# Gate and up units of a split-precision feed-forward: two 256-column matmuls on one weight slice become one of 512 columns

## The edit

g_hi and g_lo become the two halves of one tensor. In the loops of feed-forwards 1 to 3, each w_hi slice of a gate or up unit meets both halves in one matmul of 512 columns, which fills a PSUM bank of its own per unit; w_lo with g_hi is added to the first half. Blocks alternate between the bank pairs mx and gu. ScalarE copies the second halves (w_hi times g_lo) of both units to tmp, VectorE adds them to the first halves and then scales by rstd in a second instruction. On ScalarE the next weight rounding moves ahead of silu, on VectorE the next weight split moves ahead of the hidden product. Blocks 0 and 1, the tails, feed-forward 0 and all down units stay as they are.

```diff
@@ -97,8 +97,8 @@
         w_hi = sb("w_hi", [P, RING, D], F32R)
         w_lo = sb("w_lo", [P, RING, D], F32R)
         x = sb("x", [P, KB, SEQ])
-        g_hi = sb("g_hi", [P, KB, SEQ], F32R)
-        g_lo = sb("g_lo", [P, KB, SEQ], F32R)
+        g_both = sb("g", [P, 2, KB, SEQ], F32R)
+        g_hi, g_lo = g_both[:, 0], g_both[:, 1]
         h_hi = sb("h_hi", [P, 2, SEQ], F32R)
         h_lo = sb("h_lo", [P, 2, SEQ], F32R)
         tmp = sb("tmp", [P, 2, 4, SEQ])
@@ -185,6 +185,7 @@
         root_ready = sem("root_ready")
         acc_ready = sem("acc_ready")
         gu_scaled, silu_ready, h_ready = sem("gu_scaled"), sem("silu_ready"), sem("h_ready")
+        low_copied, gu_summed = sem("low_copied"), sem("gu_summed")
         hhi_ready, hlo_ready = sem("hhi_ready"), sem("hlo_ready")
         const_ready, eps_ready = sem("const_ready"), sem("eps_ready")
         par_ready, par_act, par_dve = sem("par_ready"), sem("par_act"), sem("par_dve")
@@ -355,19 +356,23 @@
                     f0 = NF * n + 2 + m
                     for k in range(3):
                         if k == 1:
+                            act.wait_ge(unit_done, 3 * BODY * i + (g0 + 2))
+                            act.wait_ge(hlo_ready, BODY * i + (f0 - 1))
+                            act.activation(tmp[:, m % 2, 2:4, :], (mx, gu)[m % 2][:, :, SEQ:2 * SEQ],
+                                           ACT.Copy).then_inc(low_copied, 1)
+                        n0 = g0 + k + RING
+                        if not isinstance(i, int) or n0 + 3 * BODY * i < UNITS:
+                            act.wait_ge(raw_in[n0 % RAW], (16 * 3 * BODY // RAW) * i + 16 * (n0 // RAW + 1))
+                            act.wait_ge(unit_done, 3 * BODY * i + (g0 + k + 1))
+                            act.activation(w_hi[:, n0 % RING, :], raw[:, n0 % RAW, :],
+                                           ACT.Copy).then_inc(hi_ready, 1)
+                        if k == 1:
                             act.wait_ge(gu_scaled, BODY * i + (f0 + 1))
                             act.activation(tmp[:, m % 2, 2, :], tmp[:, m % 2, 0, :],
                                            ACT.Silu).then_inc(silu_ready, 1)
                             act.wait_ge(h_ready, BODY * i + (f0 + 1))
                             act.activation(h_hi[:, m % 2, :], tmp[:, m % 2, 3, :],
                                            ACT.Copy).then_inc(hhi_ready, 1)
-                        n0 = g0 + k + RING
-                        if isinstance(i, int) and n0 + 3 * BODY * i >= UNITS:
-                            continue
-                        act.wait_ge(raw_in[n0 % RAW], (16 * 3 * BODY // RAW) * i + 16 * (n0 // RAW + 1))
-                        act.wait_ge(unit_done, 3 * BODY * i + (g0 + k + 1))
-                        act.activation(w_hi[:, n0 % RING, :], raw[:, n0 % RAW, :],
-                                       ACT.Copy).then_inc(hi_ready, 1)
 
             def ffn_loop(n, first, last):
                 with act.Fori(first, last) as i:
@@ -668,6 +673,15 @@
                 hidden(1, NF * n + 2)
                 split_after(g + 1)
 
+            def sum_gu(m, n_wide, n_f):
+
+                dve.wait_ge(low_copied, n_wide)
+                dve.tensor_tensor(tmp[:, m, 0:2, :], (mx, gu)[m][:, :, 0:SEQ], tmp[:, m, 2:4, :],
+                                  ALU.add).then_inc(gu_summed, 1)
+                dve.wait_ge(gu_summed, n_wide)
+                dve.tensor_tensor(tmp[:, m, 0:2, :], tmp[:, m, 0:2, :],
+                                  rstd[:, :].unsqueeze(1).broadcast_to([P, 2, SEQ]), ALU.mult).then_inc(gu_scaled, 1)
+
             def ffn_turn(n, i):
 
                 base = FFN_BASE[n]
@@ -676,15 +690,15 @@
                     f1 = BODY * i + (NF * n + 2 + m + 1)
                     for k in (-1, 0, 1):
                         if k == 1:
-                            scale_gu(m % 2, 3 * BODY * i + (g0 + 2))
+                            sum_gu(m % 2, BODY * i + (BODY * TURNS * (n - 1) + m + 1), f1)
+                        n0 = g0 + k + RING
+                        if not isinstance(i, int) or n0 + 3 * BODY * i < UNITS:
+                            dve.wait_ge(hi_ready, 3 * BODY * i + (n0 + 1))
+                            dve.tensor_tensor(w_lo[:, n0 % RING, :], raw[:, n0 % RAW, :],
+                                              w_hi[:, n0 % RING, :].bitcast(F32),
+                                              ALU.subtract).then_inc(lo_ready, 1)
+                        if k == 1:
                             hidden(m % 2, f1)
-                        n0 = g0 + k + RING
-                        if isinstance(i, int) and n0 + 3 * BODY * i >= UNITS:
-                            continue
-                        dve.wait_ge(hi_ready, 3 * BODY * i + (n0 + 1))
-                        dve.tensor_tensor(w_lo[:, n0 % RING, :], raw[:, n0 % RAW, :],
-                                          w_hi[:, n0 % RING, :].bitcast(F32),
-                                          ALU.subtract).then_inc(lo_ready, 1)
 
             def ffn_loop(n, first, last):
                 with dve.Fori(first, last) as i:
@@ -1002,6 +1016,16 @@
                                  kb == 0, kb == KB - 1)
                 last.then_inc(unit_done, 1)
 
+            def wide_unit(bank, s):
+
+                for kb in range(KB):
+                    cols = slice(P * kb, P * kb + P)
+                    pe.matmul(bank.rearrange("p (r t) -> p r t", r=2), w_hi[:, s, cols], g_both[:, :, kb, :],
+                              start=kb == 0, stop=False, skip_group_check=True)
+                    last = pe.matmul(bank[:, 0:SEQ], w_lo[:, s, cols], g_hi[:, kb, :], start=False, stop=kb == KB - 1,
+                                     skip_group_check=True)
+                last.then_inc(unit_done, 1)
+
             def two_units(bank, n, ready, first, hi, lo, kbs=range(KB)):
 
                 for kb in kbs:
@@ -1032,7 +1056,7 @@
             def ffn_first(n, norm_index):
 
                 if n:
-                    pe.wait_ge(gu_scaled, NF * n - 1)
+                    pe.wait_ge(gu_scaled, NF * n)
                 if n == 1:
                     pe.wait_ge(mix_read, KB - 1)
                 if n == 3:
@@ -1079,9 +1103,9 @@
                         f0 = NF * n + 2 + m
                         pe.wait_ge(gu_scaled, BODY * i + (f0 - 1))
                         pe.wait_ge(lo_ready, 3 * BODY * i + (g0 + 1))
-                        column_unit(gu[:, m % 2, 0:SEQ], g0 % RING)
+                        wide_unit((mx, gu)[m % 2][:, 0, :], g0 % RING)
                         pe.wait_ge(lo_ready, 3 * BODY * i + (g0 + 2))
-                        column_unit(gu[:, m % 2, SEQ:2 * SEQ], (g0 + 1) % RING)
+                        wide_unit((mx, gu)[m % 2][:, 1, :], (g0 + 1) % RING)
                         pe.wait_ge(lo_ready, 3 * BODY * i + (g0 + 3))
                         pe.wait_ge(hlo_ready, BODY * i + f0)
                         down_unit((g0 + 2) % RING, (m + 1) % 2)
```

## The computation

```python
def swiglu_ffn(h, w_in, w_out):
    gate, up = jnp.split(h @ w_in, 2, axis=-1)      # w_in (1024, 2 * 2816)
    return (jax.nn.silu(gate) * up) @ w_out         # w_out (2816, 1024)

def reference(x, ...):
    h = x
    for layer in range(2):
        h = h + 0.5 * swiglu_ffn(rms_norm(h, ffn1_norm[layer]), ffn1_w_in[layer], ffn1_w_out[layer])
        h = h + mixer(rms_norm(h, mix_norm[layer]))  # S5, then stick-breaking attention
        h = h + 0.5 * swiglu_ffn(rms_norm(h, ffn2_norm[layer]), ffn2_w_in[layer], ffn2_w_out[layer])
    return rms_norm(h, final_norm)
```

## The kernel as it stood

| | |
|---|---|
| median of 3 runs | 1069.37 us |
| profiled execution | 1067.29 us, span 1065.6 us, granted TensorE clock 0.992 |
| TensorE matmuls (PE) | 1021.0 us busy, 96%, 8580 instructions |
| VectorE (DVE) | 727.7 us busy, 68% |
| ScalarE (ACT) | 546.3 us busy, 51% |
| DMA | 160 GB/s read over the span |
| waits of TensorE from 560 to 735 us and from 900 to 1060 us | none listed |
| longest wait group of TensorE, in the first 250 us | 12.3 us for h_lo, 6 times, at most 2.8 us |
| ScalarE rounding of a 128x1024 unit (L369) | 1049 ns each, x177 |
| VectorE split of a 128x1024 unit (L685) | 1224 ns each, x178 |
| ScalarE silu on 128x256 (L359) | 417 ns each |
| VectorE scaling of gate and up, 128x512 from PSUM (L635) | 690 ns each, x88 |

### Its profile

The page is one execution under the profiler, slowest core; times in us unless marked ns, Lnnn a source line. Parts: engine busy times, 40 slices in busy tenths (PEclk is TensorE's granted clock), DMA queues, the critical chain, the costliest instruction groups (busy, mean ns, idle before and its releaser), DMA issues.

```text
span 1065.6 us, 21840 instructions
## 1 busy us (share of the span) xinstructions
PE 1021.0 (96%) x8580; PEld 1001.3 (94%) x8580; DVE 727.7 (68%) x853; ACT 546.3 (51%) x768; POOL 149.5 (14%) x162
## 2 busy tenths in 40 slices
PE   6998999998879999999999999999999999999997
PEld 6998999998879999999999999999899899999996
DVE  5899957876977665655586555557666586665565
ACT  6434446457526544444465444446489765444443
POOL 4875470210320100000010000001000010000000
PEclk9999999999999999999999999999999999999999
DMA  6644536444016455555545555554543156555551
GB/s 220 207 150 139 176 108 208 144 157 141 1 40 217 151 191 188 188 180 185 182 138 201 186 186 180 185 184 140 199 149 119 49 187 210 177 178 183 189 186 53
DMA packets 48887, 171.81 MB, mean 161 GB/s; under 512 B 6080, under 2 KB 6080, under 8 KB 48832
## 3 DMA queue, kind: packets, MB, share of 16 engines
q1 hardware_dynamic: 48688, 170.99, 48.3%
q10 hardware_dynamic: 144, 0.03, 0.0%
HBM read 169.95 MB, written 1.05 MB: 160 GB/s over the span
## 4 chain that ended last, share of the span: by engine, by line
PE 75%; DVE 15%; issue 5%; ACT 3%; DMA 2%; POOL 0%; SPq 0%; DVEq 0%; ACTq 0%; POOLq 0%
PE gu L994 16%; PE gu L995 16%; PE gu L996 16%; PE acc L994 7%; PE acc L995 7%; PE acc L996 7%; DVE w_lo L626 4%; DVE g_lo L702 1%; DMA raw<-wstream_dram 1%; ACT w_hi L308 1%; DVE s_memory L740 1%; ACT s_memory L455 1%; DVE h_lo L648 1%; DVE tmp L635 1%; DVE tmp L831 1%
## 5 line engine op out<-in xcount | busy, mean ns | idle before, releaser
L994 PE MATMUL gu<-g_hi,w_hi 128*128 128x256 f32 x1536 | 438.2, 285 | 6.0 <-DVE g_lo L702 2.8
L995 PE MATMUL gu<-g_lo,w_hi 128*128 128x256 f32 x1536 | 434.6, 283 | 0.0
L996 PE MATMUL gu<-g_hi,w_lo 128*128 128x256 f32 x1536 | 434.5, 283 | 0.0
L994 PEld LDWEIGHTS gu<-g_hi,w_hi 128*128 128x128 f32 x1536 | 294.6, 192 | 8.4 <-DVE w_lo L947 3.1
L995 PEld LDWEIGHTS gu<-g_lo,w_hi 128*128 128x128 f32 x1536 | 294.7, 192 | 0.1
L996 PEld LDWEIGHTS gu<-g_hi,w_lo 128*128 128x128 f32 x1536 | 294.6, 192 | 0.0
L685 DVE TENSOR_TENSOR w_lo<-raw,w_hi 128x1024 fp32r<-128x1024 f32 x178 | 213.3, 1224 | 104.3 <-ACT w_hi L369 104.3
L369 ACT ACTIVATE w_hi<-raw 128x1024 fp32r<-128x1024 f32 x177 | 180.2, 1049 | 98.4 <-PE gu L996 92.6
L626 DVE TENSOR_TENSOR w_lo<-raw,w_hi 128x1024 fp32r<-128x1024 f32 x140 | 180.8, 1306 | 51.6 <-ACT w_hi L308 51.2
L994 PE MATMUL acc<-h_hi,w_hi 128*128 128x256 f32 x704 | 201.9, 287 | 12.3 <-DVE h_lo L648 12.3
L996 PE MATMUL acc<-h_hi,w_lo 128*128 128x256 f32 x704 | 200.6, 285 | 0.0
(11 more groups left out here) (224 smaller groups left out, 1156.0 us busy)
## 6 DMA issues: line engine op xcount, KB each, us to landing
raw<-wstream_dram SPq DMA_DIRECT2D x318, 512.0 KB, 4.1
raw<-wstream_dram SPq DMA_DIRECT2D x4, 256.0 KB, 5.2
x<-x_in_dram SPq DMA_DIRECT2D x4, 256.0 KB, 6.1
out_dram<-g_out SPq DMA_DIRECT2D x4, 256.0 KB, 2.4
s_memory<-b_re_dram SPq DMA_DIRECT2D x1, 256.0 KB, 4.1
s_memory<-b_im_dram SPq DMA_DIRECT2D x1, 256.0 KB, 4.6
s_memory<-c_re_dram SPq DMA_DIRECT2D x1, 256.0 KB, 4.8
s_memory<-c_im_dram SPq DMA_DIRECT2D x1, 256.0 KB, 4.7
```

What stands on the lines that cost most here:

```text
L994: pe.matmul(dst, a, hi, start=start, stop=False, skip_group_check=check)
L995: pe.matmul(dst, a, lo, start=False, stop=False, skip_group_check=check)
L996: return pe.matmul(dst, b_, hi, start=False, stop=stop, skip_group_check=check)
```

## Measured

About level: a run takes 0.29% less time than it did.

Over 20 runs each the changed kernel took 1066.32 us (median) and the kernel before 1068.74 us: ratio 0.9971, 95% interval 0.9962 to 0.9981. The change is a gain, but one of 2.4 us and not of the 6.9 us forecast.

What follows compares the result with a forecast made beforehand. The prediction took TensorE to bound the loops of the last three feed-forwards. A gain of 12.8 us less 5.9 us given back in the tails made 6.9 us net, so 1062.5 us, range 1057.5 to 1067.

Steps and rivals of the forecast that it cites:

- What bounds the loops: Loops of the last three feed-forwards: TensorE sets the pace, and the added ScalarE and VectorE work makes nothing wait.
- What a merged pair gains: Gate and up units in the loops: a pair falls from 0.240 to 0.227 us; 960 pairs give 12.8 us.
- The way named as the strongest against it: Wide matmuls: reading g as separated halves costs 0.025 us more each, 24 us, about 1086 us; slower overall had chance 0.05.
- The tails: Behind the three loops: longer chain to h_lo costs 1.5 us, plus 0.7 us split delay in the first two; 5.9 us.
- the first term: Loops: the gain of 12.8 us from 960 pairs of 256-column matmuls becoming single ones of 512 columns.
- the second: Three tails: 1.5 + 2.2 + 2.2 = 5.9 us given back to the longer chain and the earlier weight split.

## Afterwards

### Why the prediction was half right

The main cause of the measured 2.4 us: the 960 merged matmuls gained 6.8 us instead of 12.8, because a 512-column matmul that alternates with a 256-column one runs at 0.353 us a pair and not at the sum of the two paces, 0.347; and the three tails of the loops gave 4.3 us of it back.

- **What bounds the loops: right.** The forecast took TensorE as the limit in all 60 blocks, and room for the added work on ScalarE and VectorE. After the change TensorE is busy 100 of 100 us in the last loop, with VectorE at 67% and ScalarE at 52%. With the wide matmul cut back into two narrow ones and the added work kept, matmuls start every 0.120 us as before.
- **What a merged pair gains: the step that failed.** The forecast subtracted the pace of an unbroken run of 512-column matmuls (0.227 us, attention projection) from two 256-column starts (0.240 us), 13.3 ns a pair. That run's pace doesn't hold in a mix. In the changed kernel the wide one is followed after 236 ns and the narrow one after 117 (means of some 900 in the trace): 6.3 ns more together, half of the gain, 960 x 0.0063 = 6.0 us. Two kernels show the cause together: with the eight wide matmuls of a unit ahead of its eight narrow ones the kernel took 1061.86 us (0.9924 of the kernel before) and a wide one settled at 227 ns, and with all matmuls of the loops' gate and up units 512 wide, weights still alternating, the pair took 0.4533 us, twice the settled pace. So neither the order of the weights nor the split of g takes the time, but the change of size. The trace of before already held a warning, in the attention's 384- and 128-column matmuls, which alternate (each row gathers one of either; timeline of TensorE):

```profile
785.50 0.39 PE L1341 MATMUL mx<-sp_hi,neg_r 128*128 128x384 f32 x2
785.74 0.45 PE L1341 MATMUL mx<-sp_lo,neg_r 128*128 128x384 f32 x2
786.02 0.45 PE L1341 MATMUL mx<-sp_hi,neg_r 128*128 128x384 f32 x2
786.31 0.46 PE L1341 MATMUL mx<-sp_lo,neg_r 128*128 128x384 f32 x2
```

  By columns at 2.4 GHz and 13.3 ns each a pair would take 0.173 + 0.067 = 0.240 us. The first does (785.50 to 785.74); the next take 0.28 to 0.29. They lose some 45 ns a pair and not 6, and no run varied them, so that the cause is the same is not shown.
- **The way named as the strongest against it: it did not come.** The forecast held it possible that reading g in two separated halves costs 25 ns a matmul. With the halves side by side in memory the kernel took 0.9975 of the time before, against 0.9971 with the change as made, and the pair stayed at 0.353 us: nothing to gain there.
- **The tails: right in kind, too large.** The forecast saw that the last down unit waits for the longer chain and put 1.5 us on the third tail and 2.2 on each of the others, 5.9 us. The tails lengthened by 1.35, 1.47 and 1.47 us, 4.3 in all. The chain's own part came to 1.35 us of the 1.5 (copy 0.60 us, sum 0.69, the two hand-offs 0.03 each). The weight split ahead of the hidden product cost 0.5 us and not 0.7 (the waits for h_lo are 1.8 us in the first two tails, 1.3 in the third), and some 0.4 us came back right away: the next weight split, which used to stand ahead of the first x update, is now done while TensorE waits, and a wait of 0.32 us for g behind the first tail is gone. With block 21 of each loop left in the old form, the waits for h_lo after 520 us shrank from 4.9 to 0.5 us, the tails went back to 6.33, 16.84 and 5.95 us, and the kernel took 1063.74 us (0.9948 of the kernel before, 2.5 us less than the change by that ratio, where 4.0 us was expected and lies within the interval). With only the matmuls put back to three narrow ones, it took 1073.32 us, 4.0 us more than the kernel before.

The sum as it should have stood: 60 x 0.113 - 4.3 = 2.5 us. With the first term at half its forecast size, the overestimate of 1.6 us in the second covered a part of the error by luck, not by a better reading.

What stays open is why TensorE needs some matmuls to settle after a change of size. The traces show that it does, not where in the engine the time goes.

### What to carry to other kernels

Take the pace of a matmul from a place where it has the neighbours that it will have in the new kernel; the pace of a uniform run was a lower bound here. Where two sizes must mix, issue all of one size and then all of the other: the same 32 matmuls of gate and up took 5.59 us in runs of eight and 5.65 us alternating. Where a change lengthens the way from one unit's result to the next engine's input, look at the last pass of the loop, where no other unit covers it.

### What the runs showed of the hardware

- Uniform runs with new weights for each matmul start every 120 ns at 256 columns and 227 ns at 512, at a granted clock of 1.00 (2.4 GHz): the columns at 2.4 GHz (106.7 and 213.3 ns) plus 13.3 ns at either size. The Trainium skill, page "TensorE: Matmul & The Clock Gate", section "Back-to-back issue gap", gives the isolated gap of a single warm matmul as N / 2.4 + 2.5 ns, by which an estimate is 109 and 216 ns. The starts measured here, each with a weight load of its own, are 11 ns longer at both sizes, and the measurement decides.
- A change of size has a settling time of some five matmuls: behind narrow ones the wide ones started 233, 236, 229, 232 and 231 ns apart, then 227. A rare change up and down costs 20 ns, in units of runs of eight (2.793 us instead of 2.773) and once a block with all wide (10.153 us instead of 10.133) alike; a permanent alternation costs 6.3 ns a pair.
- The new idle time in the tails can be followed by a stretch at half clock (1.2 GHz). The rows are the changed kernel from 737 to 741 us, in and behind its second tail, with a granted clock of 0.57; the kernel before from 725 to 755 us, with 1.00; and two matmuls of the changed kernel's tail in that stretch, which start 0.21 us apart instead of 0.120:

```profile
737.00:741.00 4.00, 4.00 (x21) 3.82 (x20) 3.87 (x8) 3.37 (x8) 0.55 (x1) 0.57 0.09 35
...
725.00:755.00 30.00, 28.06 (x179) 24.83 (x178) 20.88 (x27) 16.04 (x26) 3.89 (x3) 1.00 0.46 151
...
738.91 0.41 PE L1009 MATMUL acc<-h_lo,w_hi 128*128 128x256 f32 x1
739.12 0.41 PE L1010 MATMUL acc<-h_hi,w_lo 128*128 128x256 f32 x1
```

  It isn't there in every execution: the kernel that was all wide had the same waits and kept its full clock there. The traces of the kernels with g side by side, with runs of eight and with three narrow matmuls have such a stretch behind their first tail (granted clock 0.91 from 535 to 555 us). The two traces without these waits, of the kernel before and of the one with block 21 as before, have 1.00 from 535 to 555 and from 725 to 755 us. It cost little in the changed kernel: the same stage took 18.36 us in the run with three narrow matmuls, where the clock stayed up, and 18.38 in this one. In the kernel with runs of eight, which had it there too, the stage took 18.86 us.
